# GpSimd takes part in the residual updates between sublayers

## The edit

- GpSimd gets an `update` of its own: in every second pair of tiles (1, 3, 5, 7 of the eight pairs of the two halves) it adds the product to `x` in VectorE's place, and it adds the four squares of a half together, three additions per half.
- TensorE sums the squares once per half (`sum_half`) and no longer after each pair; the second half's sum stands inside unit 2. The last half of the result's own sum of squares (`half_rms(..., 1)`) stands behind the first pair of tiles of unit 0.
- ScalarE's order at the start of the update is another, and squares wait for GpSimd's sums.
- VectorE makes the first low half before the second pair's product; its split of the weights of unit 2 comes behind the last low half and no longer between the halves.
- At the start of the MLP ScalarE and VectorE split the next weights before the first Gelu and convolution; VectorE evacuates the first two units first.

```diff
+
+def pair_squares(i):
+
+    return sqa[:, :] if i in (2, 4) else sq[:, 0, :] if i in (0, 6) else sq[:, 1, :]
+
+def product_place(t, n):
+
+    return ut[:, (t // 2) % 2, 0:2 * HB].rearrange("p (e c) -> p e c", e=2)[:, t % 2:t % 2 + n, :]
 def packed(eng, blocks):
     for src, r0, b, lo, n in PACK:
@@ -551,6 +559,35 @@
                        allow_slow_non_contiguous=True).then_inc(d_pages, 16)
     pool.dma_start(outs["new_conv_sample"][:, :, 0, :], a["state_conv"][:, :, 1, :]).then_inc(d_state, 16)
+    def update(p, name):
+
+        base, pooled, k0 = SQB[f"x{p}"], 6 * (p - 1), 2 * KD * (p - 1)
+
+        def added(i):
+
+            h, t = i // 4, 2 * (i % 4)
+            pool.wait_ge(u_mul, k0 + KD * h + t + 2)
+            pool.tensor_tensor(x[:, t:t + 2, HALF[h]], x[:, t:t + 2, HALF[h]], product_place(t, 2), ALU.add).then_inc(x_added, 1)
+
+        def summed(i):
+
+            h, g = i // 4, i % 4
+            pool.wait_ge(sq_done, base + i + 1)
+            if g > 1:
+                pool.wait_ge(sq_pooled, pooled + 3 * h + g - 1)
+            pool.tensor_tensor(pair_squares(4 * h), pair_squares(4 * h), pair_squares(i), ALU.add).then_inc(sq_pooled, 1)
+
+        added(1)
+        summed(1)
+        added(3)
+        summed(2)
+        summed(3)
+        added(5)
+        summed(5)
+        added(7)
+        summed(6)
+        summed(7)
+
     def mlp(l):
         def tile(i, u):
...
@@ -596,7 +633,9 @@
         pool.wait_ge(cv_ready, g + 1)
         pool.dma_start(outs["new_chunkv_sample"][0, :, 0, g * 512:(g + 1) * 512],
                        cvo[0:NS, :, :].rearrange("p a b -> p (a b)")).then_inc(cv_sent, 16)
+    update(1, "m_sgu")
     mlp(0)
+    update(2, "m_ffn0")
     pool.wait_ge(mm_done, U_DN[0] + 4 * KD)
     pool.wait_ge(idx_ready, 1)
...
@@ -697,7 +737,8 @@
             if kk == 2:
                 half_rms(name, 0)
         mm.then_inc(mm_done, 1)
-        half_rms(name, 1)
+        if name == "m_ffn1":
+            half_rms(name, 1)
     def half_rms(name, h):
@@ -708,17 +749,16 @@
         pe.wait_ge(sq_done, SQB[name] + KD + h)
         pe.matmul(psum[:, 6 + h, 0:HB], ones[:, :], sq[:, 1, HALF[h]], start=False, stop=True).then_inc(ss_done, 1)
-    def sum_pair(name, h, g):
-
-        i = 4 * h + g
-        if i == 0:
-            pe.wait_ge(ln_done, SSB[name])
-        pe.wait_ge(sq_done, SQB[name] + i + 1)
+    def sum_half(p, h):
+
+        name = f"x{p}"
+        pe.wait_ge(ln_done, SSB[name])
+        pe.wait_ge(sq_pooled, 6 * (p - 1) + 3 * (h + 1))
         for e in range(2):
-            mm = pe.matmul(psum[:, 6 + h, 0:HB], ones[:, :], sq[:, i % 2, HALF[e]], start=(g == 0 and e == 0), stop=(g == 3 and e == 1))
-        mm.then_inc(ss_done if g == 3 else sq_summed, 1)
-
-    def locked_units(n, rh, rl, sem, base, m_name, x_name):
+            mm = pe.matmul(psum[:, 6 + h, 0:HB], ones[:, :], pair_squares(4 * h)[:, HALF[e]], start=(e == 0), stop=(e == 1))
+        mm.then_inc(ss_done, 1)
+
+    def locked_units(n, rh, rl, sem, base, m_name, p):
...
@@ -729,8 +769,10 @@
                     mm = product(n + e, e, weight_slot(n + e), t, t, rh, rl, t == 0, t == KD - 1, parts=(h,))
                     if h and t == KD - 1:
                         mm.then_inc(mm_done, 1)
-                if t % 2:
-                    sum_pair(x_name, h, t // 2)
+                if h == 0 and t == 1:
+                    half_rms(m_name, 1)
+                if h == 1 and t == 3:
+                    sum_half(p, 0)
     def rms(name):
@@ -892,16 +934,16 @@
     def mlp(l):
         p = 1 + 2 * l
-        locked_units(U_UP[l], xh, xl, xl_ready, XB[p], "m_attn" if l else "m_sgu", f"x{p}")
-
-        def up(i, u, slot):
+        locked_units(U_UP[l], xh, xl, xl_ready, XB[p], "m_attn" if l else "m_sgu", p)
+
+        def up(i, u, slot, between=None):
             q = 4 * i + u
             if slot < 2:
                 pe.wait_ge(evac_up, NF * l + q - 1)
-            unit(U_UP[l] + q, weight_slot(U_UP[l] + 4 + u), slot, range(KD), xh, xl, True, True)
-
-        for u in range(2, 4):
-            up(0, u, 2 if u == 2 else 1)
+            unit(U_UP[l] + q, weight_slot(U_UP[l] + 4 + u), slot, range(KD), xh, xl, True, True, between=between)
+
+        up(0, 2, 2, {1: lambda: sum_half(p, 1)})
+        up(0, 3, 1)
         with pe.Fori(1, NF // 4) as i:
             for u in range(4):
                 up(i, u, u % 2)
@@ -940,9 +982,9 @@
     mlp(0)
-    locked_units(U_KV, xkh, xkl, xkl_ready, 0, "m_ffn0", "x2")
-
-    unit(U_KV + 2, weight_slot(U_KV + 2), 2, range(KD), xkh, xkl, True, True)
+    locked_units(U_KV, xkh, xkl, xkl_ready, 0, "m_ffn0", 2)
+
+    unit(U_KV + 2, weight_slot(U_KV + 2), 2, range(KD), xkh, xkl, True, True, between={1: lambda: sum_half(2, 1)})
     for t in range(KQ):
         if t < 2:
             pe.wait_ge(evac_kv, 2)
...
@@ -1281,39 +1323,66 @@
         gain = POST[p] + KD - 1
         sq_slot_free(name, KD - 1)
-        for h in range(2):
+
+        def last_square(h):
+
             if h:
                 act.wait_ge(mm_done, (U_UP[0], U_KV, U_UP[1], U_END)[p - 1])
             else:
                 act.wait_ge(part_done, p)
             act.activation(sq[:, 1, HALF[h]], psum[:, 2 + h, 0:HB], ACT.Square).then_inc(sq_done, 1)
-            if h == 0:
-                roots()
-                rms(name, r2, 0)
+
+        def last_raw(h):
+
             act.activation(m[:, KD - 1, HALF[h]], psum[:, 2 + h, 0:HB], ACT.Copy, scale=pt[:, gain:gain + 1]).then_inc(m_ready, 1)
+
+        last_square(0)
+        roots()
+        rms(name, r2, 0)
+        last_raw(0)
         if p == 4:
+            last_square(1)
+            last_raw(1)
             rms(name, r2, 1)
             return
         dst, gains, done = (xkh, G_KVIN, xkh_ready) if p == 2 else (xh, PRE[p], xh_ready)
-        for h in range(2):
-            for g in range(4):
-                for t in (2 * g, 2 * g + 1):
-                    act.wait_ge(x_new, 2 * KD * (p - 1) + KD * h + t + 1)
-                    act.activation(dst[:, t, HALF[h]], x[:, t, HALF[h]], ACT.Copy, scale=pt[:, gains + t:gains + t + 1]).then_inc(done, 1)
-                i = 4 * h + g
-                if i < 2:
-                    act.wait_ge(ss_done, SSB[f"x{p}"])
-                elif i == 5:
-                    act.wait_ge(ss_done, SSB[f"x{p}"] + 1)
-                else:
-                    act.wait_ge(sq_summed, 6 * (p - 1) + i - 1 - (i > 5))
-                act.activation(halves(sq[:, i % 2, :]), x[:, 2 * g:2 * g + 2, HALF[h]], ACT.Square).then_inc(sq_done, 1)
-                if i == 0:
-                    rms(name, r2, 1)
-                elif i == 2:
-                    ahead_static(LOCKED[p])
-                elif i == 5:
-                    rms(f"x{p}", r1, 0)
+
+        def high(h, t):
+
+            i = 4 * h + t // 2
+            if i % 2:
+                act.wait_ge(x_added, 4 * (p - 1) + i // 2 + 1)
+            else:
+                act.wait_ge(x_new, KD * (p - 1) + i + t % 2 + 1)
+            act.activation(dst[:, t, HALF[h]], x[:, t, HALF[h]], ACT.Copy, scale=pt[:, gains + t:gains + t + 1]).then_inc(done, 1)
+
+        def squares(i):
+
+            h, g = i // 4, i % 4
+            pooled = 6 * (p - 1)
+            if 1 <= i < 3:
+                act.wait_ge(ss_done, SSB[f"x{p}"])
+            elif i == 6:
+                act.wait_ge(ss_done, SSB[f"x{p}"] + 1)
+            elif i >= 3:
+                act.wait_ge(sq_pooled, pooled + {3: 1, 4: 2, 5: 3, 7: 4}[i])
+            act.activation(halves(pair_squares(i)), x[:, 2 * g:2 * g + 2, HALF[h]], ACT.Square).then_inc(sq_done, 1)
+
+        high(0, 0)
+        last_square(1)
+        high(0, 1)
+        last_raw(1)
+        squares(0)
+        for i in range(1, 2 * KD // 2):
+            for t in (2 * (i % 4), 2 * (i % 4) + 1):
+                high(i // 4, t)
+            squares(i)
+            if i == 1:
+                rms(name, r2, 1)
+            elif i == 4:
+                ahead_static(LOCKED[p])
+            elif i == 6:
+                rms(f"x{p}", r1, 0)
         rms(f"x{p}", r1, 1)
     def raw(name, t, slot, m_dst, gain):
@@ -1441,9 +1510,9 @@
             fixed_wait()
             act.activation(acth[:, bass.ds(j, 1), :].rearrange("p o t -> p (o t)"), pr[:, :], ACT.Copy).then_inc(acth_ready, 1)
-        def tile(i, u, first=False):
-            if not first:
-                ahead(U_UP[l], 4, i, u)
+        def tile(i, u, first=False, second=False):
+            if not second:
+                ahead(U_UP[l], 4, i, 1 if first else u)
             q, j = 4 * i + u, 2 * i + u // 2
             if u % 2 == 0:
                 if not first:
@@ -1452,7 +1521,7 @@
                 act.activation(cc[:, 0, :], cc[:, 0, :], ACT.Gelu_apprx_tanh).then_inc(gelu_done, 1)
         for u in range(4):
-            tile(0, u, first=(u == 0))
+            tile(0, u, first=(u == 0), second=(u == 1))
         with act.Fori(1, NF // 4) as i:
             for u in range(4):
```

(116 more changed lines are left out.)

## The computation

```python
def rms_norm(x, g):
    xf = x.astype(jnp.float32)
    y = xf * lax.rsqrt(jnp.mean(xf * xf, axis=-1, keepdims=True) + EPS)
    return (y * g.astype(jnp.float32)).astype(x.dtype)
...
def run_group(x, pos, past_ckv, past_kr, conv_prev, p):
...
        x = x + rms_norm(m, p['post_mix_g'][layer])
        h = rms_norm(x, p['pre_ffn_g'][layer])
        f, cs = conv_ffn(h, conv_prev[layer], p['w_up'][layer], p['conv_w'][layer],
                         p['conv_b'][layer], p['w_down'][layer])
        conv_new.append(cs)
        x = x + rms_norm(f, p['post_ffn_g'][layer])
```

## The kernel as it stood

| | us |
|---|---|
| time, median of 3 runs (lowest to highest) | 1463.28 (1462.86 to 1465.5) |
| span of the profiled execution | 1461.2 |
| TensorE busy (share of the span) | 1409.3 (96%) |
| VectorE busy | 894.1 (61%) |
| ScalarE busy | 536.8 (37%) |
| GpSimd busy | 175.0 (12%) |
| TensorE on the chain that ended last | 91% |
| VectorE on that chain | 5% |
| TensorE waiting for `wl` of VectorE (split of a weight), 2 times | 3.0 |
| first update, VectorE: first operation, end of the last low half | 332.9, 352.1 |
| first update, TensorE: first product of unit 0 | 336.6 |
| first update, ScalarE: root of the last half sum begins (waited for TensorE) | 356.1 |
| second update, TensorE: first product of unit 0 | 732.4 |

### Its profile

How to read it: one execution, slowest core, us unless ns; L and a number is a source line. 1 busy time by engine, 2 the same in 40 slices (tenths; PEclk the granted TensorE clock), 3 DMA queues, 4 the chain that set the end, 5 groups by cost and what they waited for, 6 DMA issues and landing times.

```text
span 1461.2 us, 30495 instructions
## 1 busy us (share of the span) xinstructions
PE 1409.3 (96%) x11815; PEld 1329.9 (91%) x11815; DVE 894.1 (61%) x1518; ACT 536.8 (37%) x870; POOL 175.0 (12%) x329
## 2 busy tenths in 40 slices
PE   6999999998999999999999989998999999999997
PEld 5999999998999999999989855657999999999997
DVE  4444664227888888633375686464578888884334
ACT  4545443236222223333464212344543222223334
POOL 1000000000222222100001020100012322321000
PEclk9999999999999999999999999799999999999999
DMA  7332222321332232233425463101223233222331
GB/s 232 103 86 73 73 75 82 91 87 48 97 100 87 86 100 80 78 96 89 119 69 187 176 248 125 48 1 34 83 60 100 86 94 92 86 77 88 92 90 65
DMA packets 224370, 138.20 MB, mean 95 GB/s; under 512 B 12620, under 2 KB 220674, under 8 KB 223256
## 3 DMA queue, kind: packets, MB, share of 16 engines
q1 hardware_dynamic: 219688, 112.38, 26.5%
q0 software_dynamic: 4224, 24.62, 4.5%
q10 hardware_dynamic: 384, 0.16, 0.1%
HBM read 133.83 MB, written 3.67 MB: 94 GB/s over the span
## 4 chain that ended last, share of the span: by engine, by line
PE 91%; DVE 5%; ACT 2%; issue 1%; DMA 1%; SPq 0%; DVEq 0%; ACTq 0%
PE psum L659 76%; PE psum L1054 2%; PE psum L1183 1%; PE psum L1160 1%; PE psum L1037 1%; PE psum L718 1%; PE psum L1015 1%; PE psum L818 1%; PE psum L1163 1%; DVE ut L1686 1%; DVE x L1689 1%; DVE kt L1978 1%; DMA xn<-in_x_prompt 1%; PE psum L1172 1%; DVE wl L1647 1%
## 5 line engine op out<-in xcount | busy, mean ns | idle before, releaser
L1647 DVE TENSOR_TENSOR wl<-ws,wh 128x1024 fp32r<-128x1024 f32 x217 | 265.8, 1225 | 336.5 <-ACT wh L1243 173.5
L659 PE MATMUL psum<-xh,wh 128*128 128x260 f32 x2064 | 426.6, 285 | 11.0 <-DVE xl L1666 6.2
L659 PE MATMUL psum<-xh,wl 128*128 128x260 f32 x2064 | 421.5, 283 | 0.0
L659 PE MATMUL psum<-xl,wh 128*128 128x260 f32 x2064 | 420.6, 283 | 0.0
L659 PEld LDWEIGHTS psum<-xh,wh 128*128 128x128 f32 x2064 | 320.9, 189 | 14.3 <-issue 13.5
L659 PEld LDWEIGHTS psum<-xh,wl 128*128 128x128 f32 x2064 | 320.6, 189 | 0.0
L659 PEld LDWEIGHTS psum<-xl,wh 128*128 128x128 f32 x2064 | 320.0, 188 | 0.4
L1243 ACT ACTIVATE wh<-ws 128x1024 fp32r<-128x1024 f32 x144 | 152.2, 1057 | 319.1 <-PE psum L659 319.1
L659 PE MATMUL psum<-acth,wh 128*128 128x260 f32 x704 | 144.3, 284 | 0.0
L659 PE MATMUL psum<-acth,wl 128*128 128x260 f32 x704 | 143.2, 282 | 0.0
L659 PE MATMUL psum<-actl,wh 128*128 128x260 f32 x704 | 143.0, 282 | 0.0
(11 more groups left out here) (283 smaller groups left out, 1812.9 us busy)
## 6 DMA issues: line engine op xcount, KB each, us to landing
ws<-in_w_up SPq DMA_DIRECT2D x88, 512.0 KB, 3.8
ws<-in_w_in_a SPq DMA_DIRECT2D x32, 512.0 KB, 4.1
ws<-in_w_down SPq DMA_DIRECT2D x32, 384.0 KB, 3.4
ws<-in_w_down SPq DMA_DIRECT2D x32, 320.0 KB, 3.1
ws<-in_w_out_a SPq DMA_DIRECT2D x16, 512.0 KB, 3.9
ws<-in_w_o SPq DMA_DIRECT2D x8, 512.0 KB, 4.6
xn<-in_x_prompt SPq DMA_DIRECT2D x4, 512.0 KB, 10.1
ws<-in_w_dq SPq DMA_DIRECT2D x4, 512.0 KB, 4.6
```

The source lines that it names most:

```text
L659: mm = pe.matmul(psum[:, 2 * slot + b, 0:HB], w, r[:, k, b * HB:(b + 1) * HB], start=st, stop=en)
L1647: dve.tensor_tensor(low_, ws[:, slot4, :], f32(high), ALU.subtract).then_inc(w_low, 1)
```

## Measured

Slower: a run takes 0.54% more time than it did.

| | us |
|---|---|
| before, median of 4 runs beside those of the changed kernel | 1464.05 (1462.86 to 1465.5) |
| changed kernel, median of 4 runs | 1471.76 (1471.31 to 1475.43) |
| ratio | 1.0054, 95% interval 1.004 to 1.0068 |
| span of the profiled execution | 1469.5, before 1461.2 |

A forecast was written before the change was run, and what follows sets the result against it. TensorE's queue was taken to bound the updates, with VectorE nearly as full and, held up by GpSimd, leading after the change. Three updates at +4 us (+12) less 3.0 at the MLP entries gave +9, 1472 us, range 1442 to 1481.

The forecast's parts named there:

- VectorE is nearly as full as TensorE: Three updates feeding a next stage: per pair of tiles VectorE has 2.22 us of work, TensorE, whose queue sets the time, 2.3.
- The exclusion of the two engines: In the updates: two-input VectorE operations and GpSimd additions block each other both ways; eight of ten additions cost 1.2 us each.
- VectorE's stream in an update: Each update: 19.15 us before, 15.5 without four adds and the weight split, 25.1 with eight GpSimd additions of 1.2.
- From the last low half until the third unit runs on: End of each update: weight split 1.1 us plus last sums 1.0, so about 27.2 us in all against 23.2 before.
- TensorE's 5.3 us per update and the first product about 1 us earlier: Each update: six of eight sums of squares at 0.88 us leave TensorE, and the first product can start about 1 us earlier.
- 4 us more per update, three times: The three updates: each takes about 27.2 us until the third unit runs on, against 23.2 before; +12 us.
- The earlier split at the two MLP entries: Start of the two MLPs: splitting the next weights earlier takes away TensorE's waits of 3.0 us.
- The other side: All three updates: VectorE not held up, stream ends after 15.5 us, TensorE's savings come through, about 1444 us; chance of faster 0.38.

## Afterwards

### Why the prediction came out

The prediction said 1472 us for 1471.76 measured. **The main cause of the slowdown is that a GpSimd addition of two tiles and a VectorE operation with two tile inputs keep each other out.** In the changed kernel's first update seven VectorE operations were stretched, by 7.4 us together, and the three updates cost 12.4 us. Eight GpSimd additions set beside each update of the kernel before, written where nobody reads and waited for by nobody, made it 1.6% slower (1489.14 us), each in the first update stretching a VectorE operation by 1.1 us; as many fills of 0.79 us, which read nothing, changed nothing (ratio 1.0004); and with all additions on VectorE the changed kernel was faster (ratio 1.0020 against 1.0054), although VectorE then did ten additions more per update. That the total was hit within 0.3 us is in part luck: several terms below were off and made up for each other, and the range of 1442 to 1481 us was wide enough for the opposite outcome as well.

- *VectorE is nearly as full as TensorE in the three updates that feed a next product, so it takes over the lead when it is lengthened.* This held. TensorE's waits for low halves went from 8.6 to 25.8 us.
- *The exclusion of the two engines, seen before only as GpSimd held up by VectorE (a copy of 1.22 us instead of 0.20), holds both ways.* This was an assumption and the runs bear it out. The Trainium skill, "SBUF — State Buffer", section "Who interferes with whom", says that a VectorE instruction with two SBUF inputs contends with a GpSimd one that reads SBUF, not with one that only writes it. The runs agree on both counts: 0.70 us became 1.8 us beside additions and stayed 0.70 beside fills.
- *VectorE's stream in an update, from its first operation to the last low half, after the change: 15.5 us and eight additions of 1.2 us, 25.1.* Measured 24.9, but not in this way. The 15.5 was 0.7 too much: an addition was taken to free 0.62 us, but in the kernel before the low halves begin 1.42 us behind the start of the multiply (0.80 + 0.62), and without the addition between them 0.61 us behind it, so four additions freed 3.2 us and not 2.5. An undisturbed GpSimd addition took 1.30 us, of which VectorE lost about 1.1; seven operations were stretched, by 7.4 us. The other 2.4 us were idle time of VectorE, behind ScalarE's high halves (0.65 and 1.72 us); 14.8, 7.4 and 2.4 make 24.6, and the rest are small gaps. This step named one term for two, and mis-sized it: 7.4, not 9.6. With ScalarE's wait of 3.2 us for TensorE's first half sum, which causes the longer idle time, removed alone, nothing was gained (ratio 1.0069), since the last GpSimd additions then met the last low halves.
- *From the last low half until the third unit runs on: 2.1 us.* It took 3.2 us (358.2 to 361.35). GpSimd's last addition of squares stood in this stretch beside VectorE's weight split and lasted 2.20 us instead of 1.30; here GpSimd was the one held up, and TensorE's last half sum waited for it.
- *TensorE's 5.3 us per update and the first product about 1 us earlier are worth nothing once VectorE leads.* TensorE began 1.4 us earlier (2.25 us after VectorE's first operation, before 3.66), and lost it at the next low halves. A sum of four instructions was also priced too high, at 0.88 us; by the start of the product behind it, it takes 0.68 us in the kernel before (first rows below). So the sums taken away are 18 x 0.68, 12.2 us in all, and TensorE's busy time fell by only 6.9. Behind the longest waits its clock was granted at the lower of its two levels, 1.2 GHz. The mean granted clock of the stretches with the three updates (330 to 366, 726 to 764, 1044 to 1087 us) was 0.91, 0.87 and 0.96, against 1.00, 0.96 and 0.96 before. In the first update this did not set the time: at 352.75 TensorE waited for a low half again. The second rows below are the changed kernel's windows from 336 to 346, 347 to 352 and 352 to 360 us.

```profile
340.39 1.04 PE L718 MATMUL psum<-sq,ones 128*128 128x260 f32 x4
341.07 0.47 PE L659 MATMUL psum<-xh,wh 128*128 128x260 f32 x1
```

```profile
core 0: us, PE busy (x), PEclk, DMA share, GB/s
336.00:346.00 10.00, 6.00 (x39) 0.98 0.00 0
347.00:352.00 5.00, 4.96 (x23) 0.50 0.02 3
352.00:360.00 8.00, 6.77 (x48) 0.98 0.00 0
```

- *4 us more per update, three times: +12.* The sum held, the equality did not. With the 1.7 and 1.6 us that the earlier weight split at the start of the two MLPs gives back counted apart, the updates cost 4.7, 4.5 and 3.2 us, 12.4 in all. The third cost least because it was the slowest before: from its first root (`r2`, first half) to the root of its last half sum it took 25.75 us against 24.2 for the first update, while after the change both take 29.4 to 29.5. In the kernel before TensorE's granted clock was 0.55 and 0.60 at the start of the third update (1051 to 1055 us), and 1.00 throughout the first.
- *The earlier split at the two MLP entries: -3.0.* Made alone in the kernel before, it gave a ratio of 0.997 (0.996 to 0.9981), 2.8 to 5.9 us, and 3.4 us in its trace. This term was right, and it is a gain that the changed kernel hides.
- *The other side, 1444 us if VectorE were not held up.* It did not happen, and the run with all additions on VectorE shows that half of the idea fails without any contention: 3 us slower than before by the ratio, with the MLP entry's gain of 3.4 us in it. So the new order, with six additions of squares per update more on VectorE than in the kernel before, costs some 6 us in the three updates, and putting the additions on GpSimd some 5 more. Per pair of tiles the two engines were equally full before, 2.2 us of VectorE and 2.3 of TensorE; taking the sums from one and adding squares on the other makes the other the longer one.

How the loss divides between the four additions to the stream and the six of squares is not settled well. With only the four back on VectorE the kernel was not distinguishable from the changed one (ratio 1.0064, interval 1.0047 to 1.0081); with the six moved as well it was faster (1.0020). So the six of squares brought the gain once the four were back; the six alone were not moved.

### What to carry to other kernels

Before work goes from VectorE to GpSimd, look at what VectorE does at that time. If its operations have two tile inputs, a GpSimd addition of the same size that meets one of them can cost VectorE more (here 1.1 us) than doing it itself (0.62 to 0.8 us by the starts around it), whoever waits for the result; a run with additions for nobody beside the stage prices this in one step. A visible wait of a third engine, as ScalarE's 3.2 us here, is no cause until its removal has been timed.

### What the runs showed of the hardware

- An addition of 128x520 float32 took GpSimd 1.28 to 1.31 us undisturbed, VectorE 0.70: a ratio of 1.86. The Trainium skill, "GPSIMD Engine Reference", section "3.1 Elementwise — side-by-side cycle accounting", has 1.96 for 2048 elements; the runs agree roughly.
- Of those 1.30 us VectorE loses about 1.1. With the additions for nobody, GpSimd 0.02 us ahead was enough to hold VectorE up. Being ahead does not always suffice: an addition that began at 336.09, while a low half of VectorE was running, did not hold up the multiply of 336.32, which kept its 0.69 us, and lasted 2.08 us itself.
- A fill of 128x832 by GpSimd took 0.79 us in all 24 cases, beside VectorE operations with two tile inputs too.
- I had not expected the eight additions to cost almost their whole stretch (7.8 us per update on the mean, of 9.0). The 4 us by which TensorE's last half sum ends behind VectorE's last low half were no cushion: 4.0 us in the kernel before (352.1 to 356.1), and still 3.8 with the additions beside it (361.3 to 365.1).
